# When VectorE sums the modulation units of the first FFN: from step 3 on, one every 9/8 steps, column sums moved to steps 8, 12 and 17

## The edit

Two lines. The units that VectorE sums in the first FFN stood at steps 0, 1, 2, 3, 5, 6, 7, 8, 10, 11, 12, 13, 15, 16, 17, 18; they stand at steps 3 to 10 and 12 to 19. The column sums of chunks 5, 6 and 7 stood ahead of steps 5, 10 and 15; they stand ahead of 8, 12 and 17, and those of chunk 8 still behind the last step. The loads of units 24 to 35 follow by `ada_load_before`: they were issued ahead of tiles 29, 31, 33, 36, 42, 45, 48, 51, 57, 60, 63, 66 and are issued ahead of 36, 39, 42, 45, 48, 51, 54, 57, 63, 66, 69, 72. Units 20 to 23 are loaded where they were.

```diff
--- before.py
+++ after.py
@@ -149,7 +149,7 @@
 ROW = D // ROW_GROUPS
 ROW_COPIES = P // ROW_GROUPS
 assert D // ADA_UNITS == ROW == BLOCK_K * P and KT % ROW_GROUPS == 0
-ADA_AT += [T_FFN0 + FFN_AT["b", i * 5 // 4] for i in range(4 * ADA_UNITS)]
+ADA_AT += [T_FFN0 + FFN_AT["b", 3 + i * 9 // 8] for i in range(4 * ADA_UNITS)]
 LATE_UNIT = len(ADA_AT)
 LATE_CHUNK = LATE_UNIT // ADA_UNITS
 assert LATE_UNIT == LATE_CHUNK * ADA_UNITS
@@ -172,7 +172,7 @@
 
 
 
-ADA_COLUMNS = [{5: 5, 10: 6, 15: 7, FT: 8}, {12: 11}]
+ADA_COLUMNS = [{8: 5, 12: 6, 17: 7, FT: 8}, {12: 11}]
 
 
 class Steps:

```

## The program it belongs to

```
c_act = jax.nn.silu(c)
for i in range(DEPTH):                       # DEPTH = 2
    mod = c_act @ ada_w[i] + ada_b[i]        # 1024 x 6144 weights per layer
    sh1, sc1, g1, sh2, sc2, g2 = split(mod, 6)
    h = rmsnorm(x, norm1_w[i]) * (1.0 + sc1) + sh1
    y = sliding_window_attention(h, ...) if i == 0 else hgrn2(h, ...)
    x = x + g1 * y
    h = rmsnorm(x, norm2_w[i]) * (1.0 + sc2) + sh2
    x = x + g2 * conv_ffn(h, ...)            # D_FF = 2816, conv over 3 positions
return rmsnorm(x, final_norm_w)

def conv_ffn(h, w_in, conv_w, conv_b, w_out):
    u = h @ w_in
    u = sum(up[:, j:j + S] * conv_w[j] for j in range(3)) + conv_b   # up: u padded
    a, b = u[..., :D_FF], u[..., D_FF:]
    return (jax.nn.silu(a) * b) @ w_out
```

## Where the time went without the edit

| | us |
|---|---|
| median of three runs | 645.3 |
| lowest, highest | 644.07, 648.11 |
| the profiled execution's own time | 646.02 |
| its span (core 4, the slowest) | 644.3 |
| spans of the other cores | 631.8 to 642.7 |
| first FFN on core 4, first product to last column sum | 147.2 to 353.9 |

### Profiler output for the unedited kernel

How to read it: one execution, slowest core, us unless ns; L and a number is a source line. 1 busy time by engine, 2 the same in 40 slices (tenths; PEclk the granted TensorE clock), 3 DMA queues, 4 the chain that set the end, 5 groups by cost and what they waited for, 6 DMA issues and landing times.

```text
span 644.3 us, 12079 instructions; the slowest of 8 cores (631.8 to 644.3 us)
## 1 busy us (share of the span) xinstructions
PE 575.4 (89%) x4930; PEld 548.7 (85%) x4930; DVE 434.5 (67%) x783; ACT 277.6 (43%) x538; POOL 78.4 (12%) x47
## 2 busy tenths in 40 slices
PE   2787887998699999999999899879989799999993
PEld 1466675978699999999999799869989799999992
DVE  4449896437998998999996587838956554633332
ACT  3415656436445455355555789712330132212221
POOL 1001321111112222213113021000000000000000
PEclk9699999998799999999999899879979799999997
DMA  8999955794798878896466073496955999998801
GB/s 247 339 319 300 311 196 183 214 329 146 207 294 278 295 255 249 253 305 201 150 203 193 31 225 103 147 300 243 336 203 180 353 289 327 340 328 294 301 22 37
DMA packets 36398, 153.40 MB, mean 238 GB/s; under 512 B 3952, under 2 KB 5488, under 8 KB 30192
## 3 DMA queue, kind: packets, MB, share of 16 engines
q1 hardware_dynamic: 36336, 152.57, 73.0%
HBM read 152.03 MB, written 0.52 MB: 237 GB/s over the span
## 4 chain that ended last, share of the span: by engine, by line
PE 62%; DVE 19%; ACT 7%; DMA 6%; issue 4%; SPq 1%; POOL 0%; DVEq 0%; ACTq 0%
PE ps L414 17%; PE ps L450 14%; PE ps L1331 7%; PE ps L1326 6%; DVE ada_acc L525 4%; PE ps L428 3%; DMA ada_raw<-in_ada 3%; DVE w_hi_lo L383 3%; DMA w_raw<-in_w 2%; PE ps L440 2%; ACT w_hi_lo L378 2%; PE ps L964 2%; PE ps L689 2%; PE ps L539 2%; ACT probs L1081 1%
## 5 line engine op out<-in xcount | busy, mean ns | idle before, releaser
L414 PE MATMUL ps<-in_hi_lo,w_hi_lo 128*128 128x256 f32 x1272 | 158.2, 284 | 1.0 <-POOL w_hi_lo L383 0.5
L414 PEld LDWEIGHTS ps<-in_hi_lo,w_hi_lo 128*128 128x128 f32 x1272 | 154.4, 192 | 2.5 <-issue 1.5
L383 DVE TENSOR_TENSOR w_hi_lo<-w_raw,w_hi_lo 128x1024 fp32r<-128x1024 f32 x75 | 98.6, 1326 | 20.4 <-ACT w_hi_lo L378 20.4
L378 ACT ACTIVATE w_hi_lo<-w_raw 128x1024 fp32r<-128x1024 f32 x100 | 102.8, 1050 | 7.9 <-DMA w_raw<-in_w 6.7
L383 POOL TENSOR_TENSOR w_hi_lo<-w_raw,w_hi_lo 128x1024 fp32r<-128x1024 f32 x25 | 68.2, 2729 | 280.5 <-ACT w_hi_lo L378 280.5
L450 PE MATMUL ps<-in_full,w_late 128*128 128x130 f32 x784 | 92.2, 275 | 0.0
L450 PEld LDWEIGHTS ps<-in_full,w_late 128*128 128x128 f32 x784 | 89.9, 190 | 0.0
L1379 ACT ACTIVATE ua<-ps,vec 128x254 f32<-128x254 f32 (+1 forms) x44 | 22.5, 511 | 144.3 <-DVE g_hi_lo L1412 60.8
L1331 PE MATMUL ps<-g_hi_lo,w_hi_lo 128*128 128x254 f32 x528 | 67.3, 285 | 6.1 <-DVE g_hi_lo L1412 6.1
L1331 PEld LDWEIGHTS ps<-g_hi_lo,w_hi_lo 128*128 128x128 f32 x528 | 65.3, 195 | 6.6 <-issue 6.6
L1422 DVE SCALAR_TENSOR_TENSOR ua<-ps,vec,ua 128x254 f32<-128x254 f32 (+1 forms) x44 | 18.2, 414 | 49.3 <-ACT ua L1379 49.1
(11 more groups left out here) (193 smaller groups left out, 774.7 us busy)
## 6 DMA issues: line engine op xcount, KB each, us to landing
w_raw<-in_w SPq DMA_DIRECT2D x108, 512.0 KB, 6.0
w_late<-in_w SPq DMA_DIRECT2D x82, 512.0 KB, 8.6
ada_raw<-in_ada SPq DMA_DIRECT2D x36, 1024.0 KB, 8.7
ada_late_raw<-in_ada SPq DMA_DIRECT2D x12, 1024.0 KB, 7.3
x<-in_x_win SPq DMA_DIRECT2D x2, 640.0 KB, 8.3
out<-x SPq DMA_DIRECT2D x2, 256.0 KB, 2.4
vec<-in_vec SPq DMA_DIRECT2D x1, 257.5 KB, 3.4
v_windows<-in_pos_win SPq DMA_DIRECT2D x1, 160.0 KB, 3.0
```

The costliest lines, as they stand in the source:

```text
L378: act.activation(w_hi[n % W_RING], self.raw(n), ACT.Copy).then_inc(self.hi_ready, 1)
L383: eng.tensor_tensor(w_lo[n % W_RING], self.raw(n), w_hi[n % W_RING].bitcast(F32), ALU.subtract).then_inc(ready, 1)
L414: ins = pe.matmul(ps, a[s][:, k], b[:, k, cut], start=(k == 0 and j == 0), stop=(k == KT - 1 and j == 2))
```

## Measured

The changed kernel takes 640.0 us in the median of four executions, of which one, at 662.1 us, ran with a lowered clock on one die; such executions count in no other time or ratio, and where the profile of a run comes from one (`after_third`, and all four of `after_again`, `after_no_pool`, `before_no_pool` and `after_thin`), only the cores that kept the full clock in this FFN are read. 638.3 us had been forecast, with a range of 635.8 to 642.5.

What follows compares the result with a forecast made beforehand. TensorE was taken to bound the first FFN, held up by VectorE's units at the start. Gains of 7.26 + 1.48 less 1.7 us of new stalls made 7.0, taking 645.3 to 638.3 us, range 635.8 to 642.5.

Steps and rivals of the forecast that it cites:

- What bounds the stage: First FFN: TensorE paces it but idles four times, 6.54 us together; step 0's stall with half clock costs 6.8 us.
- Steps 0 to 2: First FFN's start: without units 20 and 21 the stall goes and full clock stays, gain 7.26 us.
- What the runs of eight give back: Steps 3-10 and 12-19: VectorE's 9.43 us against TensorE's 8.57 causes about 2.0 us of stalls, 1.7 taken.
- carried leads: Time `g_lo` is ready before TensorE wants it, carried by step: add 8.57 or 10.25 us, subtract VectorE's time; below zero stalls.
- stall at step 8: First run of eight units: lead falls to -0.9, so TensorE waits 0.9 us.
- steps 6 and 10: First run of eight units: leads of -0.1 and -0.2 us, two small stalls.
- The 0.7 at step 19: Last unit of the second run: lead falls to -0.7, a stall of 0.7 us.
- Sum: First FFN: 7.26 at the start plus 1.48 for two later stalls less 1.7 gives 7.0 us, reaching the kernel's end.
- 1, the runs of eight give back 4 to 8 us: Rival: dense unit steps lose more to stalls, leaving a gain of 4 to 5 us, time 641; chance 0.15.
- 2, the start isn't cured: Rival: TensorE still waits 1 to 2 us for `g_lo` 0; gain 5.5 or 3.3, time 640 to 642; chance 0.12.
- 3, transfers bound the dense runs: Rival: at 268 GB/s a unit step takes 9.79 us, 13.5 us of stalls, time 650; chance 0.04.
- 4, the gain is absorbed later: Rival: later transfers with a pace of their own absorb the gain, time 645; chance 0.05.

Runs made afterwards that it cites:

- after_third: The changed kernel unaltered, measured again on another chip: 637.3 us, ratio to before 0.9854.
- after_again: The changed kernel unaltered, run again; down product 0 to last column sum 181.05 and 179.55 us on cores 0 and 1, idle 3.43 and 2.03.
- after_no_pool: The changed kernel with the first FFN's splits of tiles 20 to 83 all on VectorE; down product 0 to last column sum 176.56 us, no idle time.
- before_no_pool: The kernel before, with splits of tiles 20 to 83 all on VectorE; down product 0 to last column sum 178.33 and 178.17 us, idle 4.59 and 4.43.
- after_thin: The changed kernel with most unit operations on 8 of 1,024 columns; down product 0 to last column sum 176.55 and 176.56 us, no idle time.
- two_early: The changed kernel with units 20 and 21 back at steps 0 and 1: 644.3 us in one execution, against 643.7 for before beside it.
- spaced: The changed kernel's first unit at step 3, but the old spacing (units at 3-6, 8-11, 13-16, 18-21): 642.3 and 646.9 us, idle 6.42.
- leads: The changed kernel with free steps moved to 0-2, 8, 16 and 20, last unit at step 21: 639.5, 640.5 and 643.9 us, idle 2.85.
- one_early: The changed kernel with only unit 20 back at step 0: 639.6, 641.6 and 644.0 us, idle 3.45.
- no_pool_from_ffn_on: The changed kernel with splits of the first FFN and of the recurrent mixer's tiles 84 to 99 on VectorE: 632.2 us, ratio to before 0.9788.
- no_pool_again: The changed kernel with the first FFN's splits of tiles 20 to 83 on VectorE, measured for time: 635.3 us, ratio to before 0.9817.

## Looking back

### Why the prediction was right, and which steps missed

**What bounds the stage.** Right: the units at steps 0 and 1, TensorE waiting 4.59 us, the half clock behind. `two_early` restores all of it.

**Steps 0 to 2.** Forecast 4.59 + 0.47 + 2.20 = 7.26 us. The stalls went as forecast, and `g_lo` 0 came 0.45 us early instead of 0.6. The "start" part gained 5.43 us (24.27 to 18.84): 5.06 of idleness and some 0.4 of getting going again behind two stalls, which the sum had not. The term that was mis-sized is the clock: 2.20 us, read on core 4 alone, and there as 5.01 - 2.81, a busy time less a distance between starts; from busy time to busy time (5.01 - 2.97) it is 2.04. Down product 0 of before took 4.37 to 5.46 us on the eight cores, 4.47 in the middle, so the half clock was worth 1.5 us to the middle core.

**What the runs of eight give back.** Forecast 2.0 us by the carried leads, 1.7 taken. Measured: 2.02 us of listed idleness, but not all where it was put. The stall at step 8 was forecast as 0.9 us and is 0.90 on core 1. Those of 0.1 and 0.2 at steps 6 and 10 did not come: down products 5 and 9 start 8.56 or 8.57 us behind the ones before them on every core. The 0.7 at step 19 is 0.16 on core 1 and 0.84 and 0.85 on two others. Before down product 20, where nothing was forecast, 0.95 or 0.96 us stand on seven cores and 1.08 on one. The step of the prediction that failed is the carried lead at the end of the FFN: it stopped at step 19 with 8.57 us for every step, while from down product 19 to 20 and from 20 to 21 there are only 2.81. Carried on by the prediction's own numbers, the lead goes from 0 at step 19 to 2.2 (8.57 - 6.41) and then to -1.4 (2.2 + 2.81 - 6.41); 0.95 us of stall were measured. `spaced` and `leads` showed what this omission costs where a unit stands there: 4.94 and 2.85 us. That the listed idleness came out at the forecast 2.0 us is luck, as these misses cancelled. And the prediction's own test of its rule, 1.00 us at step 8 of before, proved little: the cycles that it carried (9.40, 9.65, 10.66 us) had been read in steps 6, 7 and 8 themselves. The first real test are the rows of the change. Against TensorE's own 176.56 us the change still loses 3.0 us in the rest, of which 2.0 are listed stalls and 1.0 restarts and delays too short for the list (a step of 8.86 us, several of 8.65, instead of 8.57).

**Sum.** 7.0 us forecast for the FFN, 6.0 measured there. The whole kernel gained 6.6 us by the ratio of the first measurement (1.03% of 645.3) and 9.8 by the medians of the second (647.1 to 637.3), with intervals that together reach from 0.56% to 1.76%. What lies beyond 6.0 us isn't settled. Behind the FFN the cores differ by more than that: the first gate product comes 78.5 to 87.5 us behind the last column sum before (84.3 in the middle), and 78.8 to 86.3 after (81.6), with a wait for weight tiles in it; the slowest core is the one that sets the time.

**Rivals.** 1, the runs of eight give back 4 to 8 us: no, 2 to 3. 2, the start isn't cured: no, though its margin is 0.45 us. 3, transfers bound the dense runs: no. Every stall of the change in the first FFN waits for `g_lo`, and `after_no_pool` runs the same loads with no idle time at all. 4, the gain is absorbed later: no.

**The port.** The trace had shown one 3.32 us operation; `before_no_pool` makes the same one in 1.29 us with GpSimd silent. The rule cited from the Trainium skill (SBUF — State Buffer, "Who interferes with whom") agrees, and the taps L1422 and L1424, which read PSUM, kept 0.48 us throughout. I had used it for one product and carried on the cycles of 9.43 us as they were, instead of asking what they would be without GpSimd. The answer would have named the better change.

### What to carry to other kernels

Where two engines pass work in steps, carry on the lead of the slower one from step to step with durations by step. Here it met the first stall within a tenth on most cores and the last one within half a microsecond, if the last steps, which are shorter for the consumer, are carried with their own length; small ones it missed. Test such a rule on steps other than those its durations were read from. Keep movable work out of the steps in which no lead exists yet, and out of the last ones, where it is used up at once. And price a helper engine by what it delays, not by what it takes off: here it saved VectorE 1.14 us a tile and held up the operation it met by, for example, 0.8 us (L1443, 1.18 instead of 0.42) or 2.15 (a unit, 4.75 instead of 2.60).

### What the runs showed of the hardware

- How long TensorE may be idle in this kernel before its clock falls to 0.50 is no sharp figure. Behind the stalls of up to 1.15 us of the change and of `two_early` it fell on no core, behind 1.84 us on one of eight (`one_early`), and behind 2.82 to 2.85 us on six of eight (`leads`). Behind 4.6 to 4.95 us it fell on all (before, `two_early`, `spaced`). Ahead of the mixer's value product it fell on none of eight behind 1.58 to 1.61 us (`no_pool_from_ffn_on`), on six of eight behind 2.09 to 2.14 us (the change) and on all eight behind 2.09 to 2.12 us (`no_pool_again`). Where it fell, the matmuls behind took 1.3 to 2.7 us longer. So half a microsecond of waiting can cost 1.5 us more.
- A stall costs more than its idle time: the step around one of 0.92 us in the change (core 5) took 9.64 us, 0.15 more than 8.57 + 0.92, and the next 8.65.
- GpSimd's part in the splits made the kernel slower: without its 20 tiles from number 20 on the kernel takes 632.2 us against 637.3, although VectorE is busy for 175 of the 195 us of the first FFN then.
